# Four of the nine parts of the transposed input are loaded through ScalarE's hardware queue

### What does this kernel compute?

```python
def hybrid_mixer(u, w_in, ...):
    q_a, kc, vc, ks, vs, kw, vw, g_a, q_b, k_b, v_b, gate_a, gate_b = jnp.split(u @ w_in, split_offsets(), axis=-1)
    ...                      # compressed, selected and window attention; attention with sinks
    return merged @ w_out

mix = hybrid_mixer(h, ...)
h = layer_norm(alpha * h + mix, ...)
ff = jnp.square(jax.nn.relu(h @ w_up)) @ w_down
h = layer_norm(alpha * h + ff, ...)
```

### What was edited?

Parts 1, 3, 5 and 7 (the second half of the first tile, and tiles 2, 4 and 6) are issued by ScalarE, all four ahead of its first split, instead of by SyncE in turn with the weight units. Sizes, semaphores and destinations are the same, and so is every other instruction.

```diff
+ACT_LOADS = range(1, len(X_PARTS), 2)
...
     @block.sync
...
         for part, (k, cols) in enumerate(X_PARTS):
             if part == 0 or (k % 2 == 0 and k > 0):
                 load_unit(U["kv0"] + k // 2)
-            sp.dma_start(x_raw[:, k, cols], x_t[k][:, cols]).then_inc(x_loaded[part], 16)
+            if part not in ACT_LOADS:
+                sp.dma_start(x_raw[:, k, cols], x_t[k][:, cols]).then_inc(x_loaded[part], 16)
...
     @block.scalar
...
+        for part in ACT_LOADS:
+            k, cols = X_PARTS[part]
+            act.dma_start(x_raw[:, k, cols], x_t[k][:, cols]).then_inc(x_loaded[part], 16)
         for part, (k, cols) in enumerate(X_PARTS):
             if part == 0 or (k % 2 == 0 and k > 0):
                 split(U["kv0"] + k // 2)
```

### What did one profiled run look like?

One profiled execution on the slowest core, in us unless ns is written; L12 is line 12 of the kernel. 1 busy time (PEld: TensorE's weight loads), 2 busy tenths in 40 slices (PEclk: granted clock), 3 DMA queues, 4 the chain that ended last, 5 costly groups with the idle time before them and its releaser, 6 DMA issues.

```text
span 308.6 us, 4338 instructions; the slowest of 8 cores (306.1 to 308.6 us)
## 1 busy us (share of the span) xinstructions
PE 293.8 (95%) x1572; PEld 242.7 (79%) x1572; DVE 249.1 (81%) x373; ACT 211.1 (68%) x329; POOL 46.0 (15%) x55
## 2 busy tenths in 40 slices
PE   8799997999999999999999999999999999999991
PEld 3388885999998887788877786658788888888880
DVE  2479779997976799999997992977989889889486
ACT  3465586565679598979789962616979779779430
POOL 4003000045011411883262000000000000000000
PEclk9799999999999999999999999999999999999997
DMA  7998789025783078303837999999999999996001
GB/s 166 305 331 255 265 277 320 32 68 195 218 267 140 0 244 302 139 4 134 273 136 223 292 326 337 340 334 345 331 337 317 346 315 332 348 333 255 0 0 68
DMA packets 14949, 71.37 MB, mean 231 GB/s; under 512 B 1424, under 2 KB 1696, under 8 KB 8528
## 3 DMA queue, kind: packets, MB, share of 16 engines
q1 hardware_dynamic: 14624, 70.36, 68.4%
q0 software_dynamic: 304, 0.74, 1.1%
HBM read 70.57 MB, written 0.52 MB: 230 GB/s over the span
## 4 chain that ended last, share of the span: by engine, by line
PE 73%; DVE 15%; DMA 4%; ACT 3%; issue 2%; POOL 1%; SPq 0%; DVEq 0%; ACTq 0%
PE ps L1241 46%; PE ps L1289 7%; PE ps L1573 4%; DVE w_lo L946 4%; PE ps L1439 4%; PE ps L1426 4%; PE ps L1411 4%; DVE cx_raw L982 3%; DMA x_raw<-x_t 3%; ACT w_hi L715 2%; DMA w_raw<-w_q 2%; DVE cx_lo L988 1%; PE ps L1604 1%; DVE pt_lo L1088 1%; PE ps L1635 1%
## 5 line engine op out<-in xcount | busy, mean ns | idle before, releaser
L946 DVE TENSOR_TENSOR w_lo<-w_raw,w_hi 128x1024 fp32r<-128x1024 f32 (+3 forms) x122 | 134.2, 1145 | 20.2 <-ACT w_hi L715 19.3
L715 ACT ACTIVATE w_hi<-w_raw 128x1024 fp32r<-128x1024 f32 (+3 forms) x122 | 113.0, 981 | 11.3 <-DMA w_raw<-w_q 6.5
L1241 PE MATMUL ps<-w_hi,turned_hi 128*128 128x512 f32 x64 | 25.9, 405 | 0.7 <-DVE turned_lo L1194 0.7
L1241 PE MATMUL ps<-w_hi,turned_lo 128*128 128x512 f32 x64 | 25.1, 392 | 0.0
L1241 PE MATMUL ps<-w_lo,turned_hi 128*128 128x512 f32 x64 | 25.0, 391 | 0.0
L1088 DVE TENSOR_TENSOR pt_lo<-ps,pt_hi 128x512 fp32r<-128x512 f32 (+1 forms) x32 | 21.2, 683 | 3.7 <-ACT pt_hi L815 3.4
L1241 PE MATMUL ps<-w_hi,u_hi 128*128 128x256 f32 (+1 forms) x96 | 21.7, 321 | 0.5 <-DVE u_lo L1212 0.5
L1241 PE MATMUL ps<-w_lo,u_hi 128*128 128x256 f32 (+1 forms) x96 | 21.5, 319 | 0.0
L1241 PE MATMUL ps<-w_hi,u_lo 128*128 128x256 f32 (+1 forms) x96 | 21.5, 318 | 0.0
L815 ACT ACTIVATE pt_hi<-ps 128x512 fp32r<-128x512 f32 (+1 forms) x32 | 18.1, 596 | 3.0 <-PE ps L1426 2.8
L1241 PE MATMUL ps<-w_hi,xh 128*128 128x256 f32 (+3 forms) x56 | 18.8, 335 | 0.2 <-DVE v_all L972 0.2
(11 more groups left out here) (197 smaller groups left out, 663.0 us busy)
## 6 DMA issues: line engine op xcount, KB each, us to landing
w_raw<-w_up SPq DMA_DIRECT2D x16, 1024.0 KB, 18.1
w_raw<-w_down SPq DMA_DIRECT2D x16, 1024.0 KB, 20.2
w_raw<-w_gate SPq DMA_DIRECT2D x8, 1024.0 KB, 7.3
w_raw<-w_q SPq DMA_DIRECT2D x4, 1024.0 KB, 6.8
w_raw<-w_cmp_w SPq DMA_DIRECT2D x4, 1024.0 KB, 7.9
w_raw<-w_branch SPq DMA_DIRECT2D x4, 1024.0 KB, 5.8
w_raw<-w_out SPq DMA_DIRECT2D x4, 1024.0 KB, 14.2
x_raw<-x_t SPq DMA_DIRECT2D x7, 512.0 KB, 12.2
```

Source lines behind the costliest of these rows:

```text
L715: act.activation(hi_of(n)[:, tiles], unit(w_raw, RAW_SLOT, n)[:, tiles], ACT.Copy).then_inc(w_hi_ready, 1)
L946: dve.tensor_tensor(lo_of(n)[:, tiles], unit(w_raw, RAW_SLOT, n)[:, tiles], hi_of(n)[:, tiles], ALU.subtract).then_inc(w_lo_ready, 1)
L1241: done = pe.matmul(to, stat, moving[columns], start=first and n == 0, stop=last and n == 2)
```

### How long did it take before?

| what | value |
|---|---|
| time, median of 3 runs | 311.95 us (311.78 to 312.13) |
| the profiled execution's own time | 310.39 us |
| its span, slowest core (all cores) | 308.6 us (306.1 to 308.6) |
| PE, DVE, ACT, POOL busy | 95%, 81%, 68%, 15% |
| chain that ended last: PE, DVE, DMA, ACT | 73%, 15%, 4%, 3% |
| SyncE's and the other engines' hardware loads (q1) | 70.36 MB, 68.4% of 16 engines' span |

### What did the forecast say?

The prediction took the start of TensorE's unbroken stretch as the bound: start about unchanged, second tile at half clock 1 to 1.5 us more, taken as 0.8 us net, giving 312.7 us, range 310.7 to 314.0.

### Faster or slower?

Slower: a run takes 0.97% more time than it did.

The changed kernel takes 314.81 us (median of 4 runs, 314.42 to 315.77) against 311.91 us; the ratio is 1.0097, 95% interval 1.0071 to 1.0122: 2.9 us slower.

The account below looks back on a forecast made before the run.

Parts of the forecast that it names:

- The kernel moves with the start of TensorE's unbroken stretch: From 15.04 us TensorE runs 84 matmuls for 19.07 us without a gap; the whole kernel moves with the second tile's start.
- The sum: The forecast's reckoning: start about unchanged, second tile begun at half clock for 1 to 1.5 us more, taken as 0.8 us net.
- Part 1's wait shrinks: ScalarE's 4.43 us wait for part 1, landing at 9.47 us, should shrink as it heads a second queue.
- No bandwidth is added; with turns the second tile lands near 13.3 us: DMA engines 0.99 busy; 0.5 to 0.8 MB more moved by then, 1.6 to 2.6 us, against landing at 11.33 us.
- the net price put on it: 0.8 us net, from 1 to 1.5 us more on the second tile, since some idle time may be covered.
- The start stays where it was, and TensorE, done earlier with the first tile, idles and takes the second at the half clock: Second tile's rounding ends near 14.4 us, start about unchanged; its 12 matmuls, 2.7 us, begin at half clock: 1 to 1.5 us more.
- The clock: The kernel also moves with TensorE's clock at the second tile's start; beginning at half clock after idling costs 1 to 1.5 us.

Follow-up runs that it names:

- the order of the tiles alone: SyncE alone issues all; first weight unit, parts 0 and 1 ordered as in the kernel before, later tiles as two queues would give; 312.22 us, ratio 1.0028.

### Why was the prediction right on the side and wrong on the size?

The prediction was 312.7 us, +0.8 us, with a range of 310.7 to 314.0; the change cost 2.9 us (314.81 us). The side came out as forecast, but by another way than the forecast one.

The main cause: the first weight unit and the first half tile (part 0), on which TensorE starts, now share the DMA engines from the start with loads that are needed later. Part 0 is rounded at 8.4 us instead of 4.9 us (median of the cores), so TensorE starts 3.5 us later, and on every core it runs the six idle matmuls behind that part (matmuls on an unused tile, put there to keep it busy) slower than the 1.47 us of the full rate, in 1.6 to 2.8 us. Shown by runs: with SyncE alone issuing everything in the order that two queues give, the kernel took 0.94% more than before (0.63 to 1.24), the changed kernel's 0.97%; with part 0 put back ahead of part 1 (the second half tile) in that order and nothing else, 0.28% (0.11 to 0.44). So the order of arrival makes the loss without any second queue, and by these two runs about two thirds of it hang on part 0. By a third it is half: with part 1 alone on ScalarE's queue, part 0 was rounded at 6.5 us and 0.47% was lost (0.26 to 0.67); with tiles 2, 4 and 6 alone there, it was rounded at 10.3 us and 1.77% was lost (1.24 to 2.30). The order of the loads behind part 0 costs something too, as the 0.28% show. In the profiled execution it set the time: on the slowest core of the changed kernel, at 313.3 us against 309.6 to 311.6 us on the others, the second weight unit was issued at 2.12 us and landed at 20.4 us, and the chain that ended last runs through it and not through part 0. A run with parts 0 and 1 swapped and nothing else was not made, so the shares are rough.

Point by point:

- *The kernel moves with the start of TensorE's unbroken stretch, the 84 matmuls whose end releases the load of the last query weights.* Right in part: on core 0 the stretch still lasts 19.08 us and starts at 18.27 instead of 15.04 us. But what the kernel moves with is the landing of that load (on all eight cores, before and after, the span is this landing plus 269.2 to 269.7 us), and the start does not pass on to it in full: the load of the last query weights is issued 4.5 us later (median), but lands only 3.1 us later, since it takes less time itself (5.99 instead of 7.53 us on core 2); that is why 4.5 us at the end of the stretch became 2.9 us of time. The sum had no such term, though the kernel before showed it: there core 2's load was issued 3.0 us ahead of core 0's (31.16 against 34.12 us) and landed 0.6 us ahead (38.69 against 39.27 us).
- *Part 1's wait shrinks.* Right. It was 4.43 us on core 0; in the changed kernel part 1 is there with part 0. But core 0 had the longest such wait (the other cores 1.11 to 3.64 us), and it alone then ran the idle matmuls at the half rate; the seven others took 1.47 us, so there was less to win than core 0 showed.
- *No bandwidth is added; with turns the second tile lands near 13.3 us.* Right in size: its rounding starts between 12.2 and 14.1 us on seven cores (16.2 us on the slowest), against 9.7 to 11.4 us before. And the net price put on it, 0.8 us, is near what the order of the tiles alone measured, 0.28% or 0.9 us. That is luck as far as the mechanism goes: in that run seven of eight cores kept the full rate ahead of the second tile, and six stood still for it, for 0.5 to 3.0 us.
- *The start stays where it was, and TensorE, done earlier with the first tile, idles and takes the second at the half clock.* This is the step that failed. That two queues take turns was applied to the second tile and not to the 512 KB ahead of it, the first weight unit and part 0, whose lateness was put at nothing. On the slowest core of either kernel SyncE's queue had moved 0.56 MB by 4 us before and needed until 8 us for 0.58 MB after; part 0 came 3.5 us later (median). So TensorE was done later with the first tile, not earlier; the half rate fell on that tile; and on no core did TensorE stand still for the second tile.
- *The clock.* Right as a mechanism, at another place. In the changed kernel's slowest core TensorE stood for 3.78 us ahead of the first part and the idle matmuls then took 2.78 us, at a granted clock of 0.50 from 10 to 14 us. With 25 idle matmuls instead of 11 ahead of the first part, seven cores stayed at the full rate, and the median core reached the second tile at 14.9 instead of 16.6 us, but the eighth lost it all the same, and the time, 0.94% over the kernel before (0.58 to 1.31), cannot be told from the changed kernel's. How much of the 2.9 us is the clock is not settled.

That the second queue costs nothing by itself was not shown alone. What speaks for it is that one queue with the same order loses as much. A paced variant, in which ScalarE issued tiles 2, 4 and 6 one by one, took 1.1% more than before and does not settle it: a tile issued at 7.9 us landed at 19.1 us there, behind what SyncE had queued.

### What carries over to other kernels?

A second queue over busy DMA engines is a change of order, not of speed: write down for every early load how many bytes land ahead of it, the very first load first, since the engine that starts on it has nothing else to do. Larger packets in the other queue took more than their half here. And where eight cores each wait for early loads, the latest core sets the time, and not always by its first load: here it was once the second weight unit. So look at the spread of each early arrival over the cores and not only at its median.

### What did the runs show of the hardware?

- Two queues share the engines by packets: 122 against 132 packets from 4 to 8 us, but 0.24 against 0.49 MB, as the packets were of 2.0 and 3.7 KB (core 6; over the eight cores 0.8 to 1.1 times the packets and 1.3 to 2.0 times the bytes).
- The Trainium skill, DMA: Bandwidth & Descriptors, section Issuing engines are not separate DMA queues, says that a second issuing engine saves only the time of issuing, as all transfers interleave on the same engines. The runs agree that nothing was gained, and go further: the order of arrival that came of it cost 0.97%.
- A small difference in the start grows: with part 1 alone on the second queue, a core whose first matmul came at 7.08 us, after a stand of 1.15 us, kept the full rate, and the four cores whose first matmul came at 7.5 to 8.7 us, after stands of 1.84 to 2.64 us, lost it and ended 1.6 to 4.9 us behind the others, in one execution.
- A load that is issued later can be shorter: on core 2 the load of the last query weights took 7.53 us when it was issued at 31.16 us, with the DMA engines 0.86 to 0.88 busy from 30 to 34 us, and 5.99 us when it was issued at 36.22 us, with the engines 0.04 busy from 36 to 38 us.
- The printed clock can miss a fall. On core 1 of the changed kernel the windows from 8 to 14 us print 1.00, while the six idle matmuls there take 2.78 us instead of 1.47 us; the length of a known matmul is the safer sign.
